# Gate and up biases of the heavy experts' second rows move into the product that adds partial sums

**Profiler page.** How to read it: one execution, slowest core, us unless ns; L and a number is a source line. 1 busy time by engine, 2 the same in 40 slices (tenths; PEclk the granted TensorE clock), 3 DMA queues, 4 the chain that set the end, 5 groups by cost and what they waited for, 6 DMA issues and landing times.

```text
span 2421.7 us, 31216 instructions
## 1 busy us (share of the span) xinstructions
PE 2190.0 (90%) x9872; PEld 1639.3 (68%) x9873; DVE 1536.3 (63%) x1829; ACT 1219.9 (50%) x1490; POOL 1016.8 (42%) x459
## 2 busy tenths in 40 slices
PE   6599999998596899999999999999999999999993
PEld 2356656564254677788788877887777788777883
DVE  1066666664256565578688976687556677676686
ACT  0022222222012464578588955686555577565682
POOL 0312222200124444458558763476334656463473
PEclk9699999998797899999999999999999999999997
DMA  9201111113635887699799987798667889787796
GB/s 347 84 9 53 52 52 52 43 43 124 176 119 202 224 276 228 215 310 375 266 313 380 384 276 233 260 374 301 217 209 246 279 289 339 244 281 229 260 330 234
DMA packets 250165, 540.68 MB, mean 223 GB/s; under 512 B 14684, under 2 KB 15276, under 8 KB 248984
## 3 DMA queue, kind: packets, MB, share of 16 engines
q1 hardware_dynamic: 232680, 483.16, 56.2%
q0 software_dynamic: 17456, 57.16, 10.3%
HBM read 492.41 MB, written 47.86 MB: 223 GB/s over the span
## 4 chain that ended last, share of the span: by engine, by line
PE 76%; DVE 14%; DMA 3%; issue 3%; ACT 2%; POOL 1%; SPq 0%; DVEq 0%; POOLq 0%; ACTq 0%
PE pj L2077 14%; PE pj L2079 13%; PE pj L2078 13%; PE pj L1712 6%; DVE w_lo L1539 5%; PE pj L1874 3%; PE pj L2070 2%; PE gb L2082 2%; PE gb L2083 2%; PE sa L2083 2%; PE sa L2082 2%; PE pj L1692 1%; PE pj L1719 1%; DVE ada_late L1322 1%; PE tr L2017 1%
## 5 line engine op out<-in xcount | busy, mean ns | idle before, releaser
L694 POOL TENSOR_TENSOR w_lo<-raw,w_hi 128x2048 fp32r<-128x2048 f32 x128 | 628.3, 4921 | 510.5 <-ACT w_hi L967 492.5
L967 ACT CAST w_hi<-raw 128x2048 fp32r<-128x2048 f32 x384 | 720.9, 1913 | 2.3
L1539 DVE TENSOR_TENSOR w_lo<-raw,w_hi 128x2048 fp32r<-128x2048 f32 x256 | 632.2, 2520 | 7.2 <-ACT w_hi L967 7.1
L2077 PE MATMUL pj<-w_hi,xT 128*128 128x512 f32 x1024 | 406.8, 397 | 0.0
L2078 PE MATMUL pj<-w_hi,xT 128*128 128x512 f32 x1024 | 402.3, 393 | 0.0
L2079 PE MATMUL pj<-w_lo,xT 128*128 128x512 f32 x1024 | 402.2, 393 | 0.0
L2077 PEld LDWEIGHTS pj<-w_hi,xT 128*128 128x128 f32 x1024 | 194.8, 190 | 46.9 <-issue 6.2
L2079 PEld LDWEIGHTS pj<-w_lo,xT 128*128 128x128 f32 x1024 | 194.3, 190 | 41.3
L2078 PEld LDWEIGHTS pj<-w_hi,xT 128*128 128x128 f32 x1024 | 194.7, 190 | 40.1
L2077 PE MATMUL pj<-w_hi,actT 128*128 128x512 f32 x512 | 203.3, 397 | 14.4 <-DVE actT L1608 10.0
L1712 PE MATMUL pj<-w_in_sb,hT 128*128 128x512 f32 (+1 forms) x512 | 210.6, 564 | 0.9 <-DVE hT L1151 0.9
(11 more groups left out here) (337 smaller groups left out, 3610.1 us busy)
## 6 DMA issues: line engine op xcount, KB each, us to landing
raw<-in_w_gate SPq DMA_DIRECT2D x128, 1024.0 KB, 6.3
raw<-in_w_up SPq DMA_DIRECT2D x128, 1024.0 KB, 7.7
raw<-in_w_down SPq DMA_DIRECT2D x128, 1024.0 KB, 6.9
ada_late<-in_w_ada SPq DMA_DIRECT2D x7, 2048.0 KB
ada<-in_w_ada SPq DMA_DIRECT2D x5, 2048.0 KB
w_in_sb<-in_w_in SPq DMA_DIRECT2D x1, 9280.0 KB, 28.9
sum_dram<-blank POOLq DMA_DIRECT2D x1, 4864.0 KB, 30.9
x_in<-in_x SPq DMA_DIRECT2D x8, 512.0 KB, 3.3
```

Source lines behind the costliest of these rows:

```text
L694: nc.gpsimd.tensor_tensor(w_lo[ci][:], raw[ci][:], w_hi[ci % NHI][:].bitcast(F32), ALU.subtract).then_inc(lo_pool, 1)
L967: nc.scalar.copy(w_hi[ci % NHI][:], raw[ci][:]).then_inc(hi_ready, 1)
L1539: nc.vector.tensor_tensor(w_lo[ci][:], raw[ci][:], w_hi[ci % NHI][:].bitcast(F32), ALU.subtract).then_inc(lo_dve, 1)
L2077: nc.tensor.matmul(main[:], moved[:, k, 0, :], hi, start=False, stop=False)
```

**Timings so far.**

| What | Value |
|---|---|
| median of 3 runs | 2426.55 us (2426.36 to 2427.28) |
| the profiled execution: its own time | 2423.56 us |
| its span in the trace | 2421.7 us |
| TensorE busy (PE) | 2190.0 us, 90% |
| VectorE, ScalarE, GpSimd busy | 1536.3, 1219.9, 1016.8 us |
| chain that ended last | PE 76%, DVE 14%, DMA 3% |
| main bias products (L2070) | 192 |
| bias products of second rows (L2072) | 78, 26 in each of three banks |
| products that add partial sums (L2037) | 52 |
| PE's largest wait from 850 to 2380 us | L2070 for DVE sg_sb L1584: 31.4 us in 12 times, the longest 2.6 |

**Computes.**

```python
def expert_block(args):                      # for blocks of tokens of one expert e
    tok, e = args
    xb = xt[tok]
    g = xb @ w_gate[e] + b_gate[e]           # 1024 x 1024 each
    u = xb @ w_up[e] + b_up[e]
    g = jnp.minimum(g, SWIGLU_LIMIT)         # 7.0
    u = jnp.clip(u, -SWIGLU_LIMIT, SWIGLU_LIMIT)
    act = g * jax.nn.sigmoid(SWIGLU_ALPHA * g) * (u + 1.0)
    return act @ w_down[e] + b_down[e]
# 32 experts, the top 4 of each token; y[tok] += weight * result
```

**Patch.** The biases are now held in rows 64 to 127 only, as high and low parts of 32 experts each, with one slice for every projection and column block, in the same tile `fold` whose rows 0 to 63 receive the copied partial sums. The main bias products, and those of the second rows for the down projection, read these 64 rows. For gate and up, the second rows have no bias product any more: the product that adds the partial sums now runs over all 128 rows, its stationary side holding the identity in rows 0 to 63 and the selector in rows 64 to 127, so that it adds the bias as well. `fold` has four slices for partial sums instead of two, and the copies wait for less. An increment of a semaphore that nobody waits for (`apart`) now stands before each bias product.

```diff
-        fold = sb(ctx, "fold", [P, 2, WCOLS], F32R)
+        x_got = sb(ctx, "x_got", [P, D])
...
-        bias_hl = sb(part_d, "bias_hl", [P, 3, WCOLS], F32R)
-        pick = sb(part_d, "pick", [P, 2, NE])
-        sel = sb(part_d, "sel", [P, 2, 2 * P], F32R)
-        lower = sb(part_d, "lower", [P, P], F32R)
+        folds = ExitStack()
+        sb(folds, "fold_place", [P, 4, WCOLS])
+        fold_down = sb(folds, "fold_down", [P, 2, WCOLS])
+        folds.close()
+        fold = sb(part_d, "fold", [P, 6, WCOLS], F32R)
+        pick = sb(part_d, "pick", [P, NE])
+        sel = sb(part_d, "sel", [P, 2 * P], F32R)
...
             def copy_rest(b, i):
                 act.wait_ge(chunk_done, b * NCH + BLOCK_END[i])
-                wait(act, rest_done, b * 4 + i - 1)
-                wait(act, rest_copied, b * 4 + i - 1)
-                nc.scalar.copy(fold[CAP2:P, i % 2, :], (gb, sa, s_b)[i % 3][CAP2:P, :]).then_inc(rest_copied, 1)
+                wait(act, rest_done, b * 4 + i - 3)
+                wait(act, rest_copied, b * 4 + i - 3)
+                nc.scalar.copy(fold[0:CAP2, i, :], (gb, sa, s_b)[i % 3][CAP2:P, :]).then_inc(rest_copied, 1)
...
-                nc.scalar.copy(sel[:, :, 0:P + CAP2],
-                               pick[:, :, bass.ds(e, 1)].broadcast_to([P, 2, P + CAP2])).then_inc(sel_ready, 1)
+                nc.scalar.copy(sel[CAP2:P, 0:P + CAP2],
+                               pick[CAP2:P, bass.ds(e, 1)].broadcast_to([CAP2, P + CAP2])).then_inc(sel_ready, 1)
...
-            nc.vector.tensor_copy(lower[CAP2:P, 0:CAP2], ident[CAP2:P, CAP2:P])
-            nc.vector.tensor_copy(lower[CAP2:P, CAP2:P], ident[CAP2:P, 0:CAP2])
-            nc.vector.memset(sel[:, :, P + CAP2:].bitcast(F32), 0.0)
+            nc.vector.tensor_copy(sel[0:CAP2, P:2 * P], ident[0:CAP2, :])
+            nc.vector.memset(sel[CAP2:P, P + CAP2:].bitcast(F32), 0.0)
...
                     pe.wait_ge(rest_copied, b * 4 + i + 1)
                     apart(pe)
-                    nc.tensor.matmul((gb, sa, s_b)[i % 3][:], lower[CAP2:P, :], fold[CAP2:P, i % 2, :],
+                    nc.tensor.matmul((gb, sa, s_b)[i % 3][:], sel[:, P:2 * P], fold[:, i, :],
                                      start=False, stop=True, skip_group_check=True).then_inc(rest_done, 1)
...
                     bank_free(b, ci, heavy)
-                    nc.tensor.matmul(main[:], sel[:, blk, 0:P], bias_hl[:, which, :], start=True, stop=False)
-                    if heavy:
-                        nc.tensor.matmul(rest[:], sel[:, blk, P:2 * P], bias_hl[:, which, :], start=True, stop=False)
+                    apart(pe)
+                    bias = fold[CAP2:P, 4 + blk if which == DOWN else 2 * blk + which, :]
+                    nc.tensor.matmul(main[:], sel[CAP2:P, 0:P], bias, start=True, stop=False)
+                    if heavy and which == DOWN:
+                        nc.tensor.matmul(rest[:], sel[CAP2:P, P:2 * P], bias, start=True, stop=False)
...
-                        nc.tensor.matmul(rest[:], both, hi, start=False, stop=False)
+                        nc.tensor.matmul(rest[:], both, hi, start=(which != DOWN and k == 0), stop=False)
```

More of the change, by code:

```diff
@@ L189, in build @@
         rest_io = sb(ctx, "rest_io", [P, D])
-        folds = ExitStack()
-        fold_down = sb(folds, "fold_down", [P, 2, WCOLS])
-        folds.close()
-        fold = sb(ctx, "fold", [P, 2, WCOLS], F32R)
+        x_got = sb(ctx, "x_got", [P, D])
         sb(ctx, "g2_place", [P, D])
@@ L312, in build @@
         ids_all = sb(part_d, "ids_all", [P, NE + MAXOV + 1, 2, 2], I32)
-        x_got = sb(part_d, "x_got", [P, D])
-        bias_hl = sb(part_d, "bias_hl", [P, 3, WCOLS], F32R)
-        pick = sb(part_d, "pick", [P, 2, NE])
-        sel = sb(part_d, "sel", [P, 2, 2 * P], F32R)
-        lower = sb(part_d, "lower", [P, P], F32R)
+        folds = ExitStack()
[5 more added lines that the diff above has]
+        sel = sb(part_d, "sel", [P, 2 * P], F32R)
         xT = sb(part_d, "xT", [P, KT, 2, P], F32R)
@@ L332, in build @@
         start_d = ExitStack()
-        b_raw = sb(start_d, "b_raw", [P, 3, WCOLS])
+        b_raw = sb(start_d, "b_raw", [P, 6, WCOLS])
         blank = sb(start_d, "blank", [CH, D])
@@ L534, in _ @@
                 load_w(0, 0, ci)
[L535 to L538, removed]
+            for i, (name, blk) in enumerate((("b_gate", 0), ("b_up", 0), ("b_gate", 1), ("b_up", 1),
+                                             ("b_down", 0), ("b_down", 1))):
+                for rows_at in (CAP2, CAP2 + NE):
+                    sp.dma_start(b_raw[rows_at:rows_at + NE, i, :],
+                                 a[name][0][:, blk * WCOLS:(blk + 1) * WCOLS]).then_inc(bias_loaded, 16)
             for s in range(2):
@@ L1086, in _ @@
             act.wait_ge(bias_loaded, 12 * 16)
-            nc.scalar.copy(bias_hl[:], b_raw[:]).then_inc(bias_high, 1)
+            nc.scalar.copy(fold[CAP2:P], b_raw[CAP2:P]).then_inc(bias_high, 1)
             act.wait_ge(pick_ready, 1)
@@ L1518, in _ @@
             n_blocks = dve.value_load(blocks[0:1, 0:1], min_val=NE, max_val=NE + MAXOV)
-            nc.vector.tensor_copy(lower[CAP2:P, 0:CAP2], ident[CAP2:P, CAP2:P])
-            nc.vector.tensor_copy(lower[CAP2:P, CAP2:P], ident[CAP2:P, 0:CAP2])
-            nc.vector.memset(sel[:, :, P + CAP2:].bitcast(F32), 0.0)
[L1523 to L1526, removed]
+            nc.vector.tensor_copy(sel[0:CAP2, P:2 * P], ident[0:CAP2, :])
+            nc.vector.memset(sel[CAP2:P, P + CAP2:].bitcast(F32), 0.0)
+            nc.vector.tensor_tensor(pick[CAP2:P, :], ident[CAP2:P, 2 * NE:3 * NE], ident[CAP2:P, 3 * NE:],
+                                    ALU.add).then_inc(pick_ready, 1)
             dve.wait_ge(pick_ready, 1)
             dve.wait_ge(bias_high, 1)
-            for group in (1, 3):
-                part = slice(group * NE, (group + 1) * NE)
-                ins = nc.vector.tensor_tensor(bias_hl[part], b_raw[part], bias_hl[part].bitcast(F32), ALU.subtract)
+            ins = nc.vector.tensor_tensor(fold[CAP2 + NE:P], b_raw[CAP2 + NE:P], fold[CAP2 + NE:P].bitcast(F32), ALU.subtract)
             ins.then_inc(bias_ready, 1)
```

**Forecast.** The prediction took TensorE's stream as the bound from about 800 us on. Half-height biases +76.8, full-height sums -20.8 and dropped products -11.8 made +44.2 us, taken as +40: 2466 us, range 2444 to 2478 us.

**After the run.** Change in run time: +3.3%.

| | before | after |
|---|---|---|
| median | 2426.45 us | 2504.94 us (2502.14 to 2505.84) |
| ratio | | 1.0331, 95% interval 1.0318 to 1.0343 |
| span of the trace | 2421.7 us | 2503.7 us |

The change makes the kernel 78.5 us slower. The direction was forecast; the time lies 26.9 us above the end of the range, and the loss is nearly twice the +40 us that were expected.

What follows compares the result with a forecast made beforehand.

Steps and rivals of the forecast that it cites:

- the end of the range: Upper limit of the forecast time of the whole kernel, 2478 us; the range began at 2444 us.
- the +40 us that were expected: Whole kernel: forecast slowdown after a few microseconds come off the +44.2 us sum, giving 2466 us.
- TensorE's own stream bounds the kernel: From about 800 us on: TensorE, busy 78.94 of 80 us among light experts, pays almost any added time in full.
- a product of 64 rows among full ones costs 0.40 us: Around the sum at L2037: 1.08 us pass where three full steps make 0.68 us, an extra 0.40 us.
- 192 of them cost 76.8 us: Main biases: 192 become half height, at 0.40 us extra each, adding 76.8 us.
- a few microseconds off by overlap at chunk 9: Main bias of chunk 9: stands behind 64-row transposes that already pay a switch, so a few microseconds come off.
- the full-height sums: Sums of partial sums (L2037): 52 become full height, each saving 0.40 us, -20.8 us.
- the 52 dropped products: Four bias products in each of 13 heavy experts are removed, at 0.227 us each, giving back 11.8 us.
- +44.2 us: Whole kernel: sum of the terms 76.8 - 20.8 - 11.8, before a few microseconds come off.
- TensorE hardly waits: After 850 us: TensorE's largest wait is 31.4 us in total, at L2070 in heavy experts before chunk 6.
- its wait before chunk 6 would only take up small changes: Heavy experts: the bias of chunk 4 lies ahead of this wait, which absorbs small changes; a few microseconds come off.
- The strongest rival: Sum's 0.40 us is waiting for copied partial sums; biases stay free, 11.8 us go, about 2415 us; chance of faster 0.07.

**Why the prediction was right in direction and too small in size.**

**The main cause.** The kernel became 78.5 us slower (2426.45 to 2504.94 us) for two reasons. First, the 192 main bias products went from 128 rows of TensorE's array to 64, and one that stands among full products breaks the stream: about 0.4 us more each. With only that edit made in the kernel before, it took 2483.84 us against 2423.6; with the gate and up biases put back to full height in the changed kernel it took 2438.46 us. Second, the shifted timing changed the order of two engines. VectorE and GpSimd compute the low parts of an expert's 12 weight chunks. GpSimd's subtraction for chunk 9 now came ahead of VectorE's for chunk 8 in all 32 experts instead of in the 13 heavy ones (those of more than 128 tokens), and VectorE stood 4.4 us each time; call this the hand-over. With GpSimd made to wait for VectorE's chunk 8, the kernel before took 2375.78 us and the changed one 2421.49 us, a difference of 45.7 us. So the change itself costs 45.7 us, and the hand-over the other 32.8.

**That TensorE's own stream bounds the kernel, so that added time is paid in full:** right for what was added to the stream. With GpSimd made to wait, half-height biases made a light expert 1.97 us longer (37.49 to 39.46 us) and a heavy one 1.94 us (62.92 to 64.86 us), which is about five excursions of 0.39 us.

**That a product of 64 rows among full ones costs 0.40 us, and that the biases would pay what the sum of partial sums had paid:** right. From the product before a bias to the second behind it 1.07 us pass, and 0.68 us do at full height.

**That 192 of them cost 76.8 us, with a few microseconds off by overlap at chunk 9:** the reason was right, its size too small. The biases cost 63.4 us with the hand-over out of the way. The bias of chunk 9 stands behind 64-row transposes, and there it added nothing: from the last product before the transposes to the second behind the bias 1.53 us passed at full height in a light expert and 1.39 us at half height, while the other five biases added 0.38 to 0.40 us each. One free bias in each of 32 experts is 32 x 0.40 = 12.8 us, nearly all of the 13.4 us that the term was too high.

**That the full-height sums and the 52 dropped products give back 20.8 + 11.8 us:** too high. The rest of the change gave back 17.7 us. Every sum was priced as if it stood among full products, but two of the four in a heavy expert stood beside 64-row transposes, and one excursion served both. PE's timeline of the kernel before around such a sum:

```profile
2188.38 0.39 PE L2083 MATMUL sa<-w_lo,arT 128*128 128x512 f32 x1
2188.70 0.49 PE L2037 MATMUL gb<-fold,lower 64*128 64x512 f32 x1
2188.71 0.71 PE L2002 MATMUL tr<-ident_sb,rest_io 64*128 64x64 f32 x8
```

Sum and transposes begin 0.01 us apart: they use different halves of the array and run side by side. At full height the two no longer run side by side. Here, in the changed kernel, the other such sum of a heavy expert starts 0.39 us behind the start of its transposes:

```profile
954.63 0.46 PE L2021 MATMUL tr<-ident_sb,av_sb 64*128 64x64 f32 x4
955.02 0.50 PE L2032 MATMUL s_b<-fold,sel 128*128 128x512 f32 x1
```

Between the kernel with half-height biases and the changed one, GpSimd waiting in both, the time from the last full product before a sum to the second behind it fell from 1.07 to 0.69 us for the two sums among full products, and for the two beside transposes it rose, from 1.09 to 1.27 us and from 1.63 to 1.85 us. That makes 13 x (0.38 + 0.38 - 0.18 - 0.22) = 4.7 us where 20.8 were forecast; with the 11.8 us of the dropped products it is 16.5, close to the 17.7 measured.

Both mis-sized terms nearly cancel: +44.2 us was the sum, +45.7 us was measured without the hand-over. The two errors hid each other, so this agreement is luck and no proof of either term.

**That TensorE hardly waits, that its wait before chunk 6 would only take up small changes, and that the time therefore comes to +40 us:** this is the step that failed. It put what the change does to TensorE's waits at nothing, and they cost 33 us. The wait before chunk 6 of each heavy expert, up to 2.6 us in the kernel before, was not a fixed property of the stage. It was VectorE standing behind GpSimd, and a row of the waits of the kernel before named the subtraction (PEld are TensorE's weight loads; us in total, times, longest, from 850 to 2380 us):

```profile
PEld pj L2070 <- DVE w_lo L1539: 33.9, 12, 2.8
```

Once the order was forced the wait was gone: heavy experts went from 66.55 to 62.92 us in the kernel before and from 68.12 to 63.57 in the changed one, 0.92 us more. VectorE's share of the chain that ended last was 14% before and 20% after, and 8% in both with the order forced. In light experts the order had been right by chance before, and the change turned it: GpSimd's scatter began 0.04 us before VectorE's low part of chunk 6, where it had begun after it and had been held for 2 us more; with that delay gone GpSimd reached chunk 9 ahead of VectorE's chunk 8, and the bias of chunk 8 waited 1.3 us.

In the traces this makes 40.81 - 39.44 = 1.37 us in 19 light experts, 26 us, and 0.92 us in 13 heavy ones, 12 us: 38 us together. By the medians it is 33 us; the two executions traced lay 82 us apart, the medians 78.5. Most of the 12 us is TensorE's clock, as far as the traces can be added up. The wait before chunk 6 grew from 2.61 to 2.94 us, 4 us in 13 heavy experts, but 12 of the 13 and not 7 had a stretch at the lower clock behind it, at 1.6 us each another 8 us.

The turn in light experts needed two shifts, told here as times behind the bias of chunk 2. The half-height biases alone moved VectorE's start of chunk 6 from 7.25 to 7.52 us, yet the scatter at 7.62 us was still behind it. In the changed kernel the scatter came at 7.49 us, ahead of VectorE at 7.54. With the gate and up biases at full height VectorE started at 7.22 us and the scatter at 7.61, and again no light expert waited. GpSimd's 0.13 us come from ScalarE, whose cast of chunk 5, which GpSimd waits for, starts 0.48 us behind the start of the copy before it instead of 0.61. Why this spacing shrank stays open. It is seen in every kernel whose copies write rows 0 to 63 of their tile instead of 64 to 127, and the looser waits of the copies are not the reason, since with the old waits the kernel took 2505.16 us.

**The strongest rival, that the 0.40 us belongs to the sum's waiting and the biases stay free:** refuted. The biases paid it, and they paid it without an added semaphore increment too; at full height, with the increment, the steps stayed at 0.23 us.

**What to carry to other kernels.**

- In a dense stream of 128-row matmuls, count the places where the height changes and not the rows saved: a 64-row product among full ones cost 0.39 to 0.40 us on top of the 0.23 us of a full one, and one beside other 64-row work cost nothing extra. Group the short ones, or pad them with zero rows.
- When two engines must not run a step at once, force the order that suits the critical one. One wait on GpSimd took 48 us off the kernel before (2423.6 to 2375.8), while without it a shift of 0.13 us on other engines decided 26 us.
- Before pricing a change by one engine's stream, read each wait that this engine has, and ask whether it is fixed or the outcome of a race; minimum, median and maximum of the awaited instruction tell (2269, 2283 and 6698 ns here).

**What the runs showed of the hardware.**

- A two-input subtraction of 128x2048 took 2.28 us on VectorE and 4.6 us on GpSimd alone. The one that began second took the rest of the first on top: 6.7 us and 5.85 us.
- GpSimd's indirect DMA instruction was held too: 3.46 to 3.65 us if it began behind VectorE's subtraction, 1.60 us if it began before it. It did not hold VectorE in turn: the subtraction that began 0.04 us behind it took its usual 2.28 us.
- The wait before chunk 6 cost more than its length in some heavy experts. After it products of the same form came 0.43 us apart for about 3 us before they came 0.23 us apart again; this stretch of the kernel after (span in us, busy times, PEclk) follows a wait of 2.9 us:

```profile
core 0: us, PE busy (x) PEld busy (x) DVE busy (x) ACT busy (x) POOL busy (x), PEclk, DMA share, GB/s
949.60:951.80 2.20, 2.20 (x7) 1.71 (x6) 0.50 (x1) 0.00 (x0) 2.20 (x1) 0.50 0.00 0
```

  A granted clock of 0.50 is the lower level, 1.2 GHz. There were 7 such stretches in the 13 heavy experts before and 12 after. With half-height biases alone, where the wait was 2.15 us, there were 12 as well, so the longer wait did not decide it. With GpSimd made to wait there was none behind that bias in any expert; from the bias of chunk 6 to that of chunk 8 10.3 us passed in the kernel before without such a stretch and 11.9 us with one, so each cost 1.6 us.
